# One weight quarter of the last product: from a second bulk load into a freed buffer to single blocks through the eight-slot ring

### What is the reference?

```python
def conv_ffn(x, w_in, conv_w, conv_b, w_out):
    h = causal_depthwise_conv(x @ w_in, conv_w, conv_b)
    val, gate = jnp.split(h, 2, axis=-1)
    return (jax.nn.silu(gate) * val) @ w_out

def second_block(x, ...):
    ...
    f = conv_ffn(rms_norm_2(x, norm_ffn_g[layer]), ffn_w_in[layer], ffn_conv_w[layer], ffn_conv_b[layer], ffn_w_out[layer])
    x = x + f.astype(x.dtype)
```

### What does the change do?

b12 is no longer loaded a second time in bulk. In p7 each step now loads two blocks through the ring, b22 and then b12, and `combine_t` subtracts the slot of one from the slot of the other. The slot of b12 is given back when that difference stands, the slot of b22 as before when its low part stands. The list of ring loads grows from 66 to 77; the bytes moved are the same. The load of an output quarter (c21) stays at the first load of p2, whose number is now 55. `b12_early` and `b12_late` still serve the first bulk load, into `t_sum`.

```diff
--- before.py
+++ after.py
@@ -2274,7 +2274,7 @@
             TARGET = {"p1": "c11", "p5": "c22", "p6": "c12", "p3": "c12", "p7": "c22", "p2": "c11", "p4": "c21"}
             N_STEPS = len(DOWN) * HALF_N
             LOW_FIRST = SLOTS + 1
-            W_BLOCKS = {"p1": ("b11",), "p5": (), "p6": ("b22",), "p3": ("b22",), "p7": ("b22",), "p2": ("b21",),
+            W_BLOCKS = {"p1": ("b11",), "p5": (), "p6": ("b22",), "p3": ("b22",), "p7": ("b22", "b12"), "p2": ("b21",),
                         "p4": ("b21",)}
             W_LOADS = [(t, b) for t in range(N_STEPS) for b in W_BLOCKS[DOWN[t // HALF_N]]]
             FIRST_LOAD = {}
@@ -2317,7 +2317,7 @@
                 if p == "p1":
                     eng.wait_ge(sem("t_low"), t + 1)
                     t_combined(eng, HALF_N + k)
-                elif p in ("p6", "p4"):
+                elif p in ("p6", "p4") or (p == "p7" and n > FIRST_LOAD[t]):
                     t_combined(eng, t)
                 else:
                     eng.wait_ge(sem("t_low"), t + 1)
@@ -2416,8 +2416,8 @@
                 elif p == "p7":
                     n = FIRST_LOAD[t]
                     w_landed(dve, n)
-                    dve.wait_ge(sem("b12_early" if k < 4 else "b12_late"), 32)
-                    dve.tensor_tensor(w_slot(n), w_slot(n), y_a11[:, k, :], ALU.subtract).then_inc(sem("t_ready"), 1)
+                    w_landed(dve, n + 1)
+                    dve.tensor_tensor(w_slot(n), w_slot(n), w_slot(n + 1), ALU.subtract).then_inc(sem("t_ready"), 1)
 
             def low_s(eng, t):
                 eng.wait_ge(sem("s_high"), t + 1)
@@ -2505,12 +2505,9 @@
                 for n in range(5, W_SLOTS):
                     load_w(sp, n)
                 sp.wait_ge(sem("p4_done"), N)
-                def load_b12(dst):
-                    for done, first, end in (("b12_early", 0, 4), ("b12_late", 4, HALF_N)):
-                        sp.dma_start(dst[:, first:end, :], w_out[first * P:end * P, BANK:D].rearrange("(k p) n -> p k n", p=P))\
-                          .then_inc(sem(done), 16)
-
-                load_b12(t_sum)
+                for done, first, end in (("b12_early", 0, 4), ("b12_late", 4, HALF_N)):
+                    sp.dma_start(t_sum[:, first:end, :], w_out[first * P:end * P, BANK:D].rearrange("(k p) n -> p k n", p=P))\
+                      .then_inc(sem(done), 16)
                 load_ys(sp, y_a21, 0, (0, 4), RIGHT, "a21_early")
                 store_y(N - 1)
                 for n in range(W_SLOTS, HALF_N):
@@ -2540,10 +2537,7 @@
                         load_ys(sp, y_a12, HALF_N, (0, HALF_N), LEFT, "a12_landed")
                     elif n == 2 * HALF_N:
                         load_acc("c12")
-                    elif n == 3 * HALF_N - 3:
-                        sp.wait_ge(sem("s_ready"), 2 * HALF_N)
-                        load_b12(y_a11)
-                    elif n == 4 * HALF_N:
+                    elif n == 5 * HALF_N:
                         load_acc("c21")
                 for i in (3, 4, 5, 6):
                     for m in range(4):
```

### Where does the old version spend its time?

One profiled execution on the slowest core, in us unless ns is written; L12 is line 12 of the kernel. 1 busy time (PEld: TensorE's weight loads), 2 busy tenths in 40 slices (PEclk: granted clock), 3 DMA queues, 4 the chain that ended last, 5 costly groups with the idle time before them and its releaser, 6 DMA issues.

```text
span 1897.5 us, 22898 instructions
## 1 busy us (share of the span) xinstructions
PE 1781.9 (94%) x8709; PEld 1481.2 (78%) x8709; DVE 1185.7 (62%) x1311; ACT 811.5 (43%) x1241; POOL 781.3 (41%) x480
## 2 busy tenths in 40 slices
PE   5899999889999698999999999869999999999999
PEld 3688888668888587788888889748888888878887
DVE  3703974448889614864555643596666666669876
ACT  5323221446676522633333422635444444444443
POOL 0325322000000033576666511579999999910000
PEclk9999999999999898999999999879999999999999
DMA  7414112630000361022212430402222222187333
GB/s 317 150 45 117 47 60 78 256 136 1 0 0 1 113 220 67 23 78 67 78 56 78 136 108 23 134 1 89 78 89 78 89 78 89 56 272 280 139 118 122
DMA packets 162088, 188.31 MB, mean 99 GB/s; under 512 B 9230, under 2 KB 117319, under 8 KB 160839
## 3 DMA queue, kind: packets, MB, share of 16 engines
q1 hardware_dynamic: 161991, 187.00, 29.9%
HBM read 152.37 MB, written 34.60 MB: 99 GB/s over the span
## 4 chain that ended last, share of the span: by engine, by line
PE 53%; DVE 4%; ACT 2%; issue 1%; DMA 0%; POOL 0%; SPq 0%; ACTq 0%; DVEq 0%
PE ps L2775 21%; PE ps L1918 13%; PE ps L2807 11%; PE ps L1974 5%; PE ps L3093 1%; DVE up_lo_p L130 0%; DVE cv_lo_p L130 0%; DVE residual L1847 0%; DVE residual L2695 0%; PE ps L3106 0%; ACT cv_hi_p L127 0%; ACT residual L2939 0%; DVE residual L2715 0%; ACT residual L1692 0%; PE ps L260 0%
## 5 line engine op out<-in xcount | busy, mean ns | idle before, releaser
L2775 PE MATMUL ps<-up_hi_p,st_hi_p 128*128 128x512 f32 x616 | 246.3, 400 | 26.5 <-DVE up_lo_p L130 20.2
L2775 PE MATMUL ps<-up_lo_p,st_hi_p 128*128 128x512 f32 x616 | 244.7, 397 | 0.0
L2775 PE MATMUL ps<-up_hi_p,st_lo_p 128*128 128x512 f32 x616 | 244.0, 396 | 0.0
L2807 PE MATMUL ps<-down_ring 128*128 128x512 f32 x924 | 210.5, 390 | 0.1
L2807 PEld LDWEIGHTS ps<-down_ring 128*128 128x128 f32 x924 | 173.8, 188 | 37.0 <-issue 0.8
L130 POOL TENSOR_TENSOR in_lo<-in_raw,in_hi 128x512 fp32r<-128x512 f32 (+1 forms) x56 | 93.1, 1671 | 230.7 <-ACT in_hi L127 180.6
L1918 PE MATMUL ps<-cv_hi_p,cv_st_hi_p 128*128 128x512 f32 x420 | 164.6, 392 | 4.6 <-issue 2.6
L1918 PE MATMUL ps<-cv_lo_p,cv_st_hi_p 128*128 128x512 f32 x420 | 164.0, 390 | 0.0
L1918 PE MATMUL ps<-cv_hi_p,cv_st_lo_p 128*128 128x512 f32 x420 | 163.9, 390 | 0.0
L2775 PEld LDWEIGHTS ps<-up_hi_p,st_hi_p 128*128 128x128 f32 x616 | 118.6, 192 | 54.9 <-DVE up_lo_p L130 14.2
L130 POOL TENSOR_TENSOR st_lo_p<-up_raw,st_hi_p 128x512 fp32r<-128x512 f32 x66 | 134.4, 2036 | 25.9 <-ACT st_hi_p L127 25.9
(11 more groups left out here) (369 smaller groups left out, 4084.4 us busy)
## 6 DMA issues: line engine op xcount, KB each, us to landing
up_raw<-in_ffn_w_in SPq DMA_DIRECT2D x44, 512.0 KB, 5.1
w_raw<-in_ffn_w_out SPq DMA_DIRECT2D x66, 256.0 KB, 3.0
ada_raw_rest<-in_ada_w SPq DMA_DIRECT2D x32, 512.0 KB, 6.5
cv_raw<-in_odd_w_in SPq DMA_DIRECT2D x32, 512.0 KB, 5.4
in_raw<-in_even_w_in SPq DMA_DIRECT2D x48, 256.0 KB, 2.8
y_scratch<-residual SPq DMA_DIRECT2D x22, 512.0 KB, 2.6
ada_raw<-in_ada_w SPq DMA_DIRECT2D x8, 1024.0 KB, 18.9
residual<-in_x SPq DMA_DIRECT2D x2, 2048.0 KB, 10.2
```

The lines of the kernel that those rows point to most:

```text
L2775: last = pe.matmul(ps[:, bank(j, p), :], w[p][:, kk * P:(kk + 1) * P], x[p][:, kk, :], start=(first and w is st_hi and x is up_hi), stop=( ...
L2807: last = pe.matmul(ps[:, 4 * (i % 2) + m, :], slot[:, s, m * P:(m + 1) * P], slot[:, x, :], start=(k == 0 and s == 0 and x == 2 and DOWN[i ...
```

### How long did it take before?

| what | us |
|---|---|
| median of 3 runs (lowest, highest) | 1899.27 (1896.3, 1899.31) |
| the profiled execution's own time | 1899.27 |
| its span in the profile | 1897.5 |
| busy: TensorE matmuls (PE), 94% of the span | 1781.9 |
| busy: TensorE weight loads (PEld) | 1481.2 |
| busy: VectorE (DVE), 62% | 1185.7 |
| busy: ScalarE (ACT), 43% | 811.5 |
| busy: GpSimd (POOL), 41% | 781.3 |

### Did it help?

Slower: a run takes 0.87% more time than it did.

The changed kernel takes 1914.76 us (median; 1911.68 to 1918.47) against 1899.29 us before: a ratio of 1.0087, with a 95% interval of 1.0069 to 1.0104. It is slower: the medians are 15.5 us apart, and the interval stands for 13 to 20 us. The profiled executions have spans of 1914.4 and 1897.5 us, 16.9 us apart.

What follows compares the result with a forecast made beforehand. The prediction took TensorE to bound the last product; 22 us lost in VectorE's loop, less a lead of 6.3 us, left about 16 us of waiting on top of 1899 us: 1915 us, 1907 to 1924 in 8 of 10 cases.

Steps and rivals of the forecast that it cites:

- The loop: VectorE in p7, steps 48 to 54: 5.6 us a round instead of 2.75, 2.85 us lost in each of seven rounds.
- the round before: The p7 round ahead of those seven, where only one block is late: 2.05 us lost, 22 us with the seven.
- The landing: A pair of ring loads in p7 (512 KB) was estimated to land in 2.9 + 0.8 = 3.7 us.
- The lead: VectorE's head start on TensorE in p7: 6.3 us, used up in the first three rounds.
- the 16 us: The rest in p7, 22 - 6.3 = about 16 us, was to become waiting of TensorE.
- The way to the other side: p7 loads released earlier or a pair landing within about 1.6 us, time staying at 1899 us; within 0.2% had 0.07.

### Why was the prediction right?

**What bounds the stage.** The forecast took TensorE as the bound of the last product, so that removing the bulk reload could bring nothing. That held. Before the change TensorE waited 0.8 us in this product (from 1683 to 1894 us). A kernel that dropped the bulk reload and loaded the same blocks one by one into the freed buffer took 1900.45 us against 1900.72, no difference that the runs resolve.

**The main cause.** In p7, the product with two blocks a step, VectorE waited 22.1 us in eight waits for blocks of w_out. 16.1 us of that reached TensorE, which sets the pace. With two blocks a step, eight ring slots reach four steps ahead. The slot of b22 is given back only when VectorE has made the low part of its block (`low_t(t)`), and the block that goes into it is needed by the difference for the fourth step behind (`combine_t(t+4)`), VectorE's next piece of work but for one subtraction. So the time from issue to landing stood inside VectorE's loop. Moving the difference of p7 one step later, with everything else of the change kept, took VectorE's wait for the blocks from 22.1 to 1.0 us, TensorE's wait for VectorE from 11.7 us to nothing, and the time to 1901.58 us against 1900.72 before, ratio 1.0008 (0.9997 to 1.0019). This shows that it is the loop that costs the time, and not the depth of the ring, the loads or the operands of the difference by themselves.

**The loop.** The forecast was a loop of issue, landing, difference and two low parts of 5.6 us for seven rounds, and about 4.8 us for the round before. In the trace the first late round is 4.81 us (its last low part ends at 1800.62, the one before at 1795.81) and the next 5.58 us; the eight rounds end at 1839.7 after 43.9 us, where eight steps of TensorE of 2.72 us would be 21.8. VectorE is 22.1 us late, as forecast (22 us). The forecast had taken a step as 2.75 us, from a stretch of 64 matmuls with the end of the last in it; over eight rounds this is worth 0.2 us.

**The landing.** The pair was estimated at 3.7 us from issue to landing. It took about 3.6 us in the second late round (0.33 us of issue of the first block, 0.05, and 3.18 us for the second), and about 0.1 us between the steps of the loop that the estimate had left out came on top. The two errors, of 0.1 us each, cancelled. The Trainium skill, "DMA: Bandwidth & Descriptors", section "Rules for kernel authors", advises to issue a DMA early and to wait for it late so that its fixed setup cost overlaps with compute. The trace agrees: with the same 256 KB loads, at about 3 us each, VectorE's wait for them in p7 was 22.1 us where they were issued one step of VectorE ahead and 1.0 us where they were two ahead.

**The lead.** It was forecast that a lead of 6.3 us would cover the first three late rounds. TensorE's first wait begins at 1810.14, in the third late round, after VectorE had waited three times (until 1798.72, 1804.29 and 1810.03). With 22.1 us of lateness and 16.1 us that reached TensorE, the lead came to 6.0 us. After p7 one block a step was to suffice again, and after its sixth wait, which ended at 1839.84, TensorE did not wait for VectorE again.

**Where a step was off.** The forecast called all of the 16 us waiting of TensorE. Only 11.7 us are; 4.4 us are longer steps between the waits (18.04 us for five steps in place of 13.60). Of these, 3.6 us lie in two steps of 4.58 and 4.49 us, at a mean granted clock of 0.61 and 0.63; the other three, at full clock, took 2.97 to 3.00 us each. This did not change the sum, because VectorE set the pace of these steps: a step that ran longer was followed by a shorter wait (1.20 us behind the step of 4.58 us, 2.27 us behind one of 3.00).

**The way to the other side** was that the lead would cover all eight rounds, which needed a pair in about 1.6 us. It landed in more than twice that time.

**What was luck.** The forecast was 1915 us and the median came out at 1914.76. That the two are so near is luck: the runs spread from 1911.68 to 1918.47 us, and the terms above were off by 0.1 to 0.3 us each.

### What carries over to other kernels?

Count a ring's reach in steps, not in slots, and then look at who gives a slot back and which instruction needs the next block: where both lie on one engine in program order, with less work between them than a load takes to land, the landing time becomes part of every round. The cheap remedy here was to move the consumer one round later, with no more memory and no other loads; it brought the time back to that of the kernel before (1901.58 us against 1900.72), not below it. An engine that runs ahead of the bottleneck hides the first such rounds (here 6.0 us of lateness), so a short stretch with this fault can show nothing at all.

### What did the runs show of the hardware?

The granted clock dipped after some of TensorE's waits of 2 to 2.5 us. Stretches of the changed kernel, one for each step of TensorE behind a wait (stretch, its length, busy time of PE, PEld, DVE, ACT and POOL, granted clock with 1.00 for full speed, DMA share, GB/s):

```profile
1812.10:1814.90 2.80, 2.80 (x12) 2.11 (x12) 0.42 (x1) 1.15 (x2) 0.00 (x0) 1.00 0.51 187
1817.40:1821.80 4.40, 4.40 (x12) 3.10 (x12) 1.12 (x3) 1.15 (x2) 0.00 (x0) 0.61 0.35 119
1823.20:1826.00 2.80, 2.80 (x12) 2.05 (x12) 0.96 (x2) 1.16 (x2) 0.00 (x0) 1.00 0.59 185
1828.70:1833.00 4.30, 4.30 (x12) 3.20 (x12) 1.10 (x3) 1.15 (x2) 0.00 (x0) 0.63 0.37 122
1834.40:1837.20 2.80, 2.80 (x12) 2.09 (x12) 1.00 (x2) 1.15 (x2) 0.00 (x0) 1.00 0.55 187
1839.90:1842.50 2.60, 2.60 (x12) 2.14 (x13) 2.60 (x5) 1.15 (x2) 0.00 (x0) 1.00 0.61 165
```

The steps behind waits of 2.27 and 2.54 us had a mean granted clock of 0.61 and 0.63, so most of each ran at 1.2 GHz, the lower of the clock's two levels; the steps behind waits of 1.93, 1.20, 1.21 and once 2.52 us ran at 2.4 GHz throughout. So the length of the wait alone did not decide it. In the changed kernel both dips fell on steps that VectorE's lateness covered: the waits behind them were the shorter for it (1.20 and 1.21 us). In the kernel before with its one block a step held to four steps ahead, a dip fell behind the last wait (2.00 us), where nothing else held TensorE back:

```profile
1830.60:1833.50 2.90, 2.90 (x8) 2.24 (x9) 2.90 (x6) 1.16 (x2) 0.00 (x0) 0.54 1.02 382
1833.50:1836.50 3.00, 3.00 (x13) 2.49 (x12) 3.00 (x6) 1.15 (x2) 0.00 (x0) 0.87 0.92 332
1836.50:1842.00 5.50, 5.50 (x26) 4.54 (x25) 2.65 (x6) 2.31 (x4) 0.00 (x0) 1.00 0.54 170
```

What the dip cost is read from the chain of waits, in the row of the matmuls that follow the last wait (start us, us, what), in this kernel and in the changed one:

```profile
1830.59 63.72 PE ps L2809 x273
```

```profile
1839.84 62.15 PE ps L2801 x273
```

The same 273 matmuls took 1.6 us longer than in the changed kernel, where they began at full clock (the last of the six stretches above). The granted clock of the two slowed stretches agrees: 46% of 2.90 us and 13% of 3.00 us were withheld, 1.7 us of full clock together. This is part of the 9.0 us between the medians, where about 8 us were expected; the interval of that run, 5 to 11 us, is too wide to tell the two apart.
